# One encoder layer with a hierarchical mixture of experts on one core: the seams between blocks, the expert row store and the order of the plan rewritten

## The diff under test

1. **Warm-ups.** `warm_up` at the start of `memory_block` and `residual_block` is gone, and in `project_block` where weight parts were split ahead (`pd`). Those in `decode_attention` and `moe_block` stay.
2. **Residual blocks.** A tile is turned after the first half of the next tile (in `ro` the first one still after the second). In `rm` PE transposes `hN` itself, not the scaled rows; the logits come out unscaled, and `moe_block` multiplies them by the reciprocal root `rinv`. The stores of `hN` and the scaled rows move from SP to ACT's queue, and the waits for the last ones into `moe_block` (on SP and on POOL).
3. **Loads.** `rm` loads all six chunks of the first pair: SP waits for `used`, not for the next block.
4. **Squares** in "dd": one ACT instruction with an accumulator for each head and stream, in place of wide squares followed by sums on DVE.
5. **Routing.** Top 2 of the raw logits without the softmax in between; the gate from one exponential of their difference, computed after the choice; a cast moves to POOL; one multiply by `rinv` more.
6. **Plan.** Written right after the running sum of block counts, ahead of slots and row lists.
7. **Expert rows** are stored by a scatter by index on POOL (`store_rows`), in which padding rows have an index out of bounds and are skipped; the index table `to` is three DVE operations after `idx`. POOL issues the gather of block q+1 ahead of the scatter of block q-1. All 36 blocks of `expert_rows` are blanked during `ro`, not the last 20.

```diff
-                        warm_up(ps[0])                          # memory_block, residual_block
+                        if ahead is None:                       # project_block
+                            warm_up(ps[0])
...
-                            pe.wait_ge(scaled, n + 1)
+                            if router is not None:
+                                pe.wait_ge(ev, 2 * n + 2)
+                            else:
+                                pe.wait_ge(scaled, n + 1)
+                            src = xs[:, n % 2, :] if router is None else hN[:, n, :]
...
-                            if half == 1 and t:
+                            if t and half == (1 if t == 1 and nm else 0):
                                 turn(nm + t - 1)
...
+                            if rows is not None:
+                                act.wait_ge(scaled, n + 1)
+                                act.dma_start(rows[n * P:(n + 1) * P, :], xs[:, n % 2, :]).then_inc(written[n % 2], 16)
+                                act.dma_start(hrows[n * P:(n + 1) * P, :], hN[:, n, :]).then_inc(h_kept[n // (T - 1)], 16)
...
-                        load_chunks(sp, W_MOE + 2, W_MOE + SLOTS)
+                        for i in range(2):
+                            sp.wait_ge(written[i], 16 * ((T + 1 - i) // 2))
+                        sp.wait_ge(h_kept[1], 16)
                         sp.wait_ge(planned, 1)
                         load(None, 1)
...
+                        def store_rows(q):
+                            pool.wait_ge(out_ready, q + 1)
+                            nc.gpsimd.tensor_copy(ix[:, 1:2], to[:, bass.ds(q - 1, 1)]).then_inc(copied_to, 1)
+                            pool.wait_ge(copied_to, q)
+                            pool.sem_inc(waited, 1)
+                            pool.indirect_dma_start(out=ys, out_offset=bass.IndirectOffsetOnAxis(ap=ix[:, 1:2], axis=0),
+                                                    in_=yb[:, :], in_offset=None, bounds_check=last_row,
+                                                    oob_is_err=False).then_inc(out_stored, 16)
...
                         with pool.Fori(1, n) as q:
-                            pool.wait_ge(turned, q)
-                            gather(q, idx[:, bass.ds(q, 1)])
+                            pool.wait_ge(turned, q + 1)
+                            gather(q + 1, idx[:, bass.ds(q + 1, 1)])
+                            store_rows(q)
...
-                        def store_rows(q):
-                            act.wait_ge(out_ready, q + 1)
-                            act.dma_start(ys[bass.ds(q * P - P, P), :], yb[:, :]).then_inc(out_stored, 16)
...
-                        link(v.tensor_copy(trib[:, :], tri[:, :]))
+                        link(v.tensor_tensor(L, LOGITS[:, 0:T * 36].rearrange("p (t n) -> p t n", t=T), bc(rinv[:, :], 36), ALU.mult))
...
-                        link(v.reduce_sum(s5[:, 5], e8[:, 1], AX))
-                        link(v.reciprocal(s5[:, 5], s5[:, 5]))
-                        link(v.tensor_tensor(e8[:, 3], e8[:, 1], bc(s5[:, 5], EPG), ALU.mult))
-                        link(v.reduce_max(s5[:, 6], e8[:, 3], AX))
...
                         link(v.tensor_tensor(bp[:, 3], bp[:, 2], bp[:, 1], ALU.subtract))
+                        v.tensor_copy(plan[:, NBLK:NBLK + PAIRS], bp[0:1, 2])
+                        v.tensor_scalar(plan[:, LAST:LAST + 1], bp[0:1, 2, PAIRS - 1:], 1.0, None, ALU.subtract)
+                        v.tensor_copy(plan[:, ORDER:BOUNDS], ps[6][0:1, NE:2 * NE])
+                        v.memset(plan[:, BOUNDS:BOUNDS + 1], 0)
+                        v.tensor_copy(plan[:, BOUNDS + 1:], bp[0:1, 2]).then_inc(planned, 1)
...
+                        link(v.tensor_scalar(eq[:, 1], eq[:, 0], float(2 * NTOK), float(NSLOT), ALU.is_equal, ALU.mult))
+                        link(v.scalar_tensor_tensor(out=eq[:, 2], in0=route[:, R_BLOCK:R_BLOCK + NBLK], scalar=float(P),
+                                                    in1=eq[:, 1], op0=ALU.mult, op1=ALU.add))
+                        v.tensor_scalar(to[:, :], eq[:, 2], route[:, R_P:R_P + 1], None, ALU.add).then_inc(to_ready, 1)
...
-                                   blank=ys[PAIRS * P:, :], next_w=W_MK)
+                                   blank=ys, next_w=W_MK)
...
-                residual_block("rm", nT, hN, W_MO, (48, 50), 3, rows=xs, router=router, hrows=hrows,
+                written, h_kept = residual_block("rm", nT, hN, W_MO, (W_MOE, W_MOE + SLOTS), 3, rows=xs, router=router, hrows=hrows, factor=rinv,
```

More of the change, by code:

```diff
@@ L1251, in _ @@
                                 if b < TP:
-                                    square(b * DH, DH, prompt[:, b, :].rearrange("p (h d) -> p h d", h=DH))
+                                    for h in range(DH):
+                                        square(b * DH + h, prompt[:, b, h * P:(h + 1) * P])
+                                if b:
+                                    square_stream(b - 1)
                                 if b == TP:
-                                    square_streams(0, 4)
-                                if b == NB - 1:
-                                    square_streams(4, NB - 1)
+                                    roots(1, 0, FIRST)
                                 if b >= NB - 2:
@@ L1400, in residual_block @@
         def residual_block(tag, xT, hN, c0, chunk_range, gain, load=None, mem=None, rows=None,
[L1401 removed]
+                           router=None, hrows=None, ahead=None, blank=None, next_w=None, factor=None):
             nm = 2 if mem is not None else 0
@@ L1427, in residual_block @@
                 written = [sem(c, f"{tag}wr{i}") for i in range(2)] if rows is not None else None
-                h_kept = sem(c, tag + "hk") if rows is not None else None
+                h_kept = [sem(c, f"{tag}hk{i}") for i in range(2)] if rows is not None else None
                 groups = [(t, half) for t in range(T) for half in range(2)]
@@ L1455, in _ @@
                         load_chunks(sp, *chunk_range)
-                        if rows is not None:
-                            for t in range(T):
-                                sp.wait_ge(ev, 2 * t + 2)
-                                sp.dma_start(hrows[t * P:(t + 1) * P, :], hN[:, t, :]).then_inc(h_kept, 16)
-                                sp.wait_ge(scaled, nm + t + 1)
-                                sp.dma_start(rows[t * P:(t + 1) * P, :], xs[:, (nm + t) % 2, :]).then_inc(
-                                    written[(nm + t) % 2], 16)
-                        if rows is not None:
-                            for i in range(2):
-                                sp.wait_ge(written[i], 16 * ((T + 1 - i) // 2))
-                            sp.wait_ge(h_kept, 16 * T)
                     if blank is not None:
@@ L1555, in _ @@
                                     mem[4].high(act, mem[3][:, k:k + KT // 2, :], mem[1][:, k:k + KT // 2, :])
+                        if rows is not None:
+                            act.wait_ge(h_kept[0], 16 * (T - 1))
+                            act.wait_ge(written[1], 16 * (T // 2))
                     @block.vector
```

116 lines of the change are left out of this document (51 added, 65 removed).

## What the kernel has to compute

```
h = h + HierMoE(RMSNorm(h)):
  g_logits = x @ w_group + b_group        (4 groups);  group = argmax, g_p = softmax at it
  e_logits = x @ w_erouter + b_erouter    (8 experts of that group)
  top_p, top_i = top 2 of softmax(e_logits);  gate = g_p * top_p / sum(top_p)
  out[token] += gate * (silu(x @ w1[e]) * (x @ w3[e])) @ w2[e]     for its 2 experts e
y = RMSNorm(h)
```

## Where the time went without the edit

| | us |
|---|---|
| median of three runs | 1303.97 (1303.79 to 1307.3) |
| the profiled execution | 1306.79 |
| its span (first to last instruction) | 1305.0 |
| PE busy | 1121.2 (86% of the span) |
| DVE, ACT, POOL busy | 451.8, 309.8, 75.9 |
| moved by DMA | 325.79 MB, mean 250 GB/s |
| `rm` starts, `moe_block` starts | 676.4, 755.3 |
| first product of an expert, last one ends | 793.9, 1269.8 |

### Its profile

The page is one execution under the profiler, slowest core; times in us unless marked ns, Lnnn a source line. Parts: engine busy times, 40 slices in busy tenths (PEclk is TensorE's granted clock), DMA queues, the critical chain, the costliest instruction groups (busy, mean ns, idle before and its releaser), DMA issues. The chain is left out here.

```text
span 1305.0 us, 16788 instructions
## 1 busy us (share of the span) xinstructions
PE 1121.2 (86%) x6452; PEld 735.2 (56%) x6453; DVE 451.8 (35%) x1038; ACT 309.8 (24%) x679; POOL 75.9 (6%) x109
## 2 busy tenths in 40 slices
PE   5999989998878979998899938999999988877770
PEld 4978557777556867997668834444444433322230
DVE  5432644534865454504563251111111111111106
ACT  7120634302556343304353100000000000000002
POOL 3110002000000000000000000000000000000003
PEclk9999999999988989999999959999999988999895
DMA  8113322235208525414173279999999999999987
GB/s 281 72 54 140 142 75 76 74 105 192 102 12 325 232 66 213 180 65 194 54 286 134 81 293 428 426 429 426 388 426 425 430 428 428 427 429 428 427 341 255
DMA packets 73275, 325.79 MB, mean 250 GB/s; under 512 B 17233, under 2 KB 18018, under 8 KB 60930
## 3 DMA queue, kind: packets, MB, share of 16 engines
q1 hardware_dynamic: 64082, 299.81, 57.2%
q0 software_dynamic: 5104, 13.15, 2.8%
q10 hardware_dynamic: 4032, 12.06, 2.3%
HBM read 294.52 MB, written 35.15 MB: 253 GB/s over the span
## 5 line engine op out<-in xcount | busy, mean ns | idle before, releaser
L1960 PE MATMUL bank<-ring,xT 128*64 128x512 f32 x1152 | 267.4, 622 | 38.9 <-DMA ring<-in_w 37.4
L1960 PEld LDWEIGHTS bank<-ring,xT 128*64 128x64 f32 x1152 | 97.7, 143 | 206.0 <-issue 185.2
L1977 PE MATMUL bank<-ring,hT 128*64 128x512 f32 x576 | 127.6, 594 | 16.2 <-ACT hT L2012 14.1
L2182 DVE TENSOR_TENSOR sg<-bank,sg 128x512 f32<-128x512 f32 x18 | 12.4, 692 | 282.9 <-PE bank L1960 282.9
L1977 PEld LDWEIGHTS bank<-ring,hT 128*64 128x64 f32 x576 | 47.6, 137 | 83.7 <-issue 83.7
L213 DVE TENSOR_TENSOR ring_r<-ring,ring_r 128x512 fp32r<-128x512 f32 x128 | 80.3, 684 | 21.0 <-ACT ring_r L208 20.8
L254 PE MATMUL bank<-ring_r,nH_r 128*128 128x512 f32 x200 | 80.6, 403 | 0.3 <-PE bank L256 0.3
L256 PE MATMUL bank<-ring_r,nT_r 128*128 128x512 f32 x200 | 78.9, 395 | 0.0
L255 PE MATMUL bank<-ring_r,nH_r 128*128 128x512 f32 x200 | 78.8, 394 | 0.0
L208 ACT CAST ring_r<-ring 128x512 fp32r<-128x512 f32 x128 | 70.3, 617 | 35.6 <-PEq L1677 22.8
L2008 ACT ACTIVATE sg<-bank 128x512 f32<-128x512 f32 x18 | 10.8, 597 | 261.5 <-PE bank L1960 261.5
(11 more groups left out here) (400 smaller groups left out, 1784.8 us busy)
## 6 DMA issues: line engine op xcount, KB each, us to landing
ring<-in_w SPq DMA_DIRECT2D x96, 2048.0 KB, 30.9
ring<-in_w_in SPq DMA_DIRECT2D x6, 2048.0 KB, 11.5
expert_rows<-rozero SPq DMA_DIRECT2D x1, 10240.0 KB, 34.8
expert_rows<-yb ACTq DMA_DIRECT2D x18, 512.0 KB, 10.2
ring<-in_cache_mem_k SPq DMA_DIRECT2D x8, 1024.0 KB, 7.2
ring<-in_cache_mem_v SPq DMA_DIRECT2D x8, 1024.0 KB, 8.3
ring<-in_cache_fox_k SPq DMA_DIRECT2D x8, 512.0 KB, 6.4
ring<-in_cache_fox_v SPq DMA_DIRECT2D x8, 512.0 KB, 7.7
```

The costliest lines, as they stand in the source:

```text
L1960: ins = nc.tensor.matmul(ps[2 + i][64 * x:64 * x + 64, :], xT[:, k, 64 * x:64 * x + 64], w(2 * i + x, t)[:, k, :], start=k == 0, stop=k == ...
L1977: ins = nc.tensor.matmul(ps[5 + half][64 * x:64 * x + 64, :], hT[:, k, 64 * x:64 * x + 64], w(4 + x, t)[:, k, half * 512:(half + 1) * 512] ...
L2182: nc.vector.tensor_tensor(hh[:, :], ps[3][:, :], sg[:, :], ALU.mult).then_inc(hid_done, 1)
```

## Measured

The kernel now needs 1.7% less time.

| | before | after |
|---|---|---|
| median, us | 1305.31 (1303.79 to 1307.3, 4 runs) | 1282.56 (1281.86 to 1285.77, 4 runs) |
| span of the profiled execution | 1305.0 | 1280.0 |
| first product of an expert | 793.9 | 771.4 |
| last product of w2 ends | 1269.8 | 1242.5 |
| from there to the first final gather | 4.5 | 6.5 |

The ratio is 0.983 (95%: 0.9806 to 0.9853), 22 us less (19 to 25). The forecast was 1290.0, 14 less. The time is inside the range, and more than a third of the gain is not in the forecast's sum.

A forecast was written before the change was run, and what follows sets the result against it. PE's gap-free chain was taken to bound the kernel up to 941 us, DMA bytes after; -4.7 - 4.0 - 1.7 - 5.5 + 1.9 = -14.0 us gave 1292.8 profiled, 1290.0 by the median, range 1277 to 1299.

The forecast's parts named there:

- The rule: Expert part: earlier loads are worth only PE's earlier first block; bytes taken away count only after 941 us.
- The gaps: DMA idle before the loads of the two-block pairs: two gaps, 8 to 12 us lost, in place of one of 2.5.
- The rival in which the whole lead counts: Expert part: the stream's 14 us and all 18 stores (9 us) count, -26 in all, 1277; chance 0.12.
- warm-ups: Removed warm-ups: `pd` -2.0, `memory_block` -2.1, `ro` -0.6, `rm` 0; -4.7 us, between -5.5 and -1.
- end of `rm`: Last steps of `rm`: earlier turns and direct transposition of `hN` end it at 751.2, -4.0 us; at full clock -5.7.
- routing: Start of `moe_block`: shorter chain before the choice, lists and first gather 1.3 us earlier, gather landing sooner; -1.7 us.
- "dd": Squares in the "dd" stage: ACT and DVE work mostly beside PE; 0 us, between -1 and +1.
- end of `ro`: End of `ro`: one transposition group moves ahead of the last products; 0 us, at best -1.3.
- plan ahead, loads early: Expert loads: stream some 14 us earlier, lead beyond PE's earlier first block lost before two-block pairs' loads; 0 by itself.
- scatter: Expert-row stores skip padding; 11 of 18 stores lie between 941 and the last weights: -5.5 us, between -6 and 0.
- the end: Last store to first final gather: POOL copies indices and issues more slowly than ACT; +1.9 us, between +1 and +4.
- The blank: Blanking `expert_rows` during `ro`: 18.9 MB instead of 10.5, lands at 464 before `memory_block` starts PE at 480.4; hidden.

The follow-up runs named there:

- a_late: Changed kernel with the plan written behind the row lists and the first pair's last four chunks loaded in `moe_block`; 1287.62 us, ratio 0.986.
- e_first: Changed kernel; SP waits for the first gather before loading the second pair's last four chunks, `moe_block` runs three warm-ups, not five; 1285.38 us, ratio 0.9836.
- e_order2: Changed kernel with the pairs that have two blocks at places 6 and 10 instead of 2 and 4; 1278.36 us, ratio 0.9796.
- after_again: The changed kernel unchanged, run again as the base for other runs; 1287.03 us, ratio 0.9859.
- e_warm: Changed kernel with all warm-ups restored at the starts of `pd`, `ro`, `memory_block` and `rm`; 1294.15 us, ratio 0.9915.
- b_shift: Kernel before the change with only the 20-byte tensor `rinv` allocated and unused; 1302.06 us, ratio 0.9974.
- e_noscat: Changed kernel, but ACT stores each block of expert rows whole, padding too, instead of the scatter; 1286.92 us, ratio 0.9848.
- e_turn: Changed kernel with residual-block tiles turned after the second half of the next tile again, `rm` still transposing `hN` itself; 1292.99 us, ratio 0.9898.
- e_pad64: Changed kernel with the new tensor `rinv` in 64 bytes of each partition instead of 20; one run, 1292.76 us.

## Looking back

### Why the prediction was right, and where it wasn't

**The rule held.** An earlier stream is worth as much as PE's first block (`a_late`, `e_first`, `e_order2`). The gaps were forecast as two with 8 to 12 us in place of one: 9.9 us in two. The last weights landed 21.6 us earlier in `after_again` than before (1239.4 and 1261.1) where 16 were forecast; about what the sum left out, below. The rival in which the whole lead counts gave 1277 (its own sum of -25.8 makes 1278), nearer to 1282.56 than the forecast's 1290.0, for a reason that is false here: the lead that it counts is lost in the gaps. That the time lies inside the range is in part luck: the range was wide enough for an item of 5.2 us that no term of the sum had.

**Step by step**, forecast and then measured. Where two executions stand for a step, they are those with the least difference otherwise.

| step | forecast | measured | from |
|---|---|---|---|
| warm-ups | -4.7 | -4.7 | `e_warm` |
| end of `rm` | -4.0 | -3.8 | `b_shift` to `e_warm` |
| routing | -1.7 | -1.7 | `b_shift` to `e_warm` |
| "dd" | 0 | -1.0 | `b_shift` to `e_warm` |
| end of `ro` | 0 | -0.4 | `b_shift` to `e_warm` |
| plan ahead, loads early | 0 | 0 | `a_late` |
| scatter | -5.5 | -2.9 | `e_noscat` |
| the end | +1.9 | +2.1 | both profiles |
| addresses shifted by 20 bytes | not in it | -5.2 | `b_shift` |
| last block's w3 at full clock | not in it | -1.5 | both profiles |
| sum | -14.0 | -19.1 | |

`after_again` was 20.4 us shorter than before by its span, so 1.3 are in no row. The first profiled execution of the changed kernel, 4.6 us shorter still, had started `moe_block` at 735.2 and not 739.5.

*Warm-ups.* `pd` and `memory_block` came as worked out (2.0 and 2.1). The 0.6 of `ro` was read rightly at the first product, but a wait for DVE 16 us into the block takes it back: 0. The term of `rm` was taken as 0 and is 0.6. That the sum is right to a tenth is luck, two errors that cancel.

*End of rm.* The size is right, and so is what the sum says of it: one wait less, and the work behind it at full clock. What brings this about is the place of the turn alone; transposing `hN` itself, which takes the wait for ACT's scaled rows away, only leaves one for DVE's write-out (1.38 for 1.43). That ACT's queue with the ten stores held anything up is not to be seen in the length of `rm`.

*Routing.* The first gather is issued 22.3 us behind the start of the block, 1.3 earlier than before, as worked out; the plan is ready at 13.0, the time forecast. In the first profile the gain to the first product is 2.3 and not 1.7, as the gather landed sooner.

*"dd".* The squares were said to stand beside PE. 1.0 us is within the bound given (1). The two profiles show 4.3 us less for the stage, which would be an error of sign if it were believed: in the changed kernel's execution the stage ran at a higher clock (0.92, against the 0.86 of the earlier trace rows):

```profile
353.00:397.00 44.00, 36.28 (x420) 25.82 (x420) 27.39 (x90) 29.42 (x104) 3.20 (x12) 0.92 0.24 79
```

*Scatter.* This is the term that was mis-sized most: 0.50 us for each of 11 stores was forecast. The bytes are saved (4.9 us), 2.9 reach PE. Nothing was held up: scatters landed in 10.6 us and gathers in 10.5, of the 20 there are, and blocks stayed 23.3 apart. The Trainium skill ("SBUF — State Buffer", SBUF: two separate sides) says that POOL cannot write a DMA's descriptors while DVE holds the port pair that they share. From 940 us on ten issues of the scatter took 1014 ns each in the mean, ten of the gather 1034:

```profile
L1870 POOL DMA_INDIRECT xg<-ffn_rows,ix x10 | 10.3, 1034 | 7.9 <-POOL ix L1866 7.9
L1884 POOL DMA_INDIRECT expert_rows<-yb,ix x10 | 10.1, 1014 | 8.2 <-POOL ix L1881 8.2
```

Against 1.08 us for the first gather's issue this is no longer, so the trace shows no such hold here; nor does it test one, with 1 us for each issue in 23 and DVE mostly idle.

*The end.* POOL's copy, wait and issue (0.18, 0.82 and 1.00) and 3.04 us to landing, as worked out.

*The blank.* It lands 54.7 us after its issue at 400, at 455; `memory_block` starts at 470. Hidden.

**What the sum left out** is the largest difference: a tensor of 20 bytes a partition was taken for a name. The first expert product was to come at 783 to 785. Without the 5.2 us of the addresses it would have been at 776.6 in the first profile and at 780.7 in `after_again`, and what then remains is the 1.4 of "dd" and `ro` and the clock of the early stages.

### What to carry to other kernels

Ask of every transfer that starts earlier whether the engine that frees its slots also starts earlier; if not, the lead comes back as a gap in the stream, and the order of uneven work is where to spend it (8 us here, more than the scatter). When two versions differ by a few us, measure the spacing of the same products in both before you divide the gain among the edits: a new tensor ahead of the others is an edit of its own. A filler ahead of a stage is worth its time only if no later wait of the stage takes it back (`pd` 2.0 us, `ro` none). And bytes saved are worth their time only where the stream is the limit; even there two fifths of them were lost on the way.

### What the hardware showed that was not expected

*Addresses and products.* The 512-column products of split float32 start 233.3 ns apart in one layout and 229.2 ns in another, which differ by 20 bytes in each partition; 64 bytes give 233.2 again. It goes with the address of the operand loaded as weights: where the moving one is shifted (320 columns) the spacing stays at 147 ns. The products of 64 rows in the expert part don't care (64 of them 13.95 us in both).

*The clock.* Stretches of some 3 to 10 us at the lower level (1.2 GHz) stand near the starts of stages and behind waits of PE in every execution, but not the same ones: one that begins at 415 to 419 us is in `b_shift`, `e_warm`, `e_noscat` and `e_first`, and not in `after_again` or `e_order2`. Where PE is busy each costs about half its length: that one lasts 3.4 us, and the last product of `ro` comes 1.6 us later (66.2 and 64.6 us after the start). Near the end such a stretch can fall on the last block's w3, as in `e_warm`:

```profile
1236.52 8.78 PE L1965 MATMUL bank<-ring,xT 128*64 128x512 f32 x32 [3.88 <-DMA ring<-in_w]
```

It is 8.78 us there and in `before`, and 9.60 in `e_turn` and `e_pad64`, and the last w2 then starts 1.5 or 2.3 us later. In `after_again` it falls on w1 (8.46 us), where nothing is lost, as w3 has to wait for its weights anyway; w3 takes 7.09 behind a wait of 2.51. The length of the wait doesn't decide it, for in `e_first` the group is at full speed behind the same wait:

```profile
1229.70 7.09 PE L1966 MATMUL bank<-ring,xT 128*64 128x512 f32 x32 [3.88 <-DMA ring<-in_w]
```

What decides it is open. For a comparison of two executions it means that 1.5 to 2.3 us at the end of the products can be this alone.
